# Order of the last norm, its root buffers and its stores, and the place of the table loads, in a two-layer hybrid backbone

### What is the reference?

```python
def rms_norm(x, g):
    xf = x.astype(jnp.float32)
    y = xf * lax.rsqrt(jnp.mean(xf * xf, axis=-1, keepdims=True) + EPS)
    return (y * g.astype(jnp.float32)).astype(x.dtype)

def swiglu(h, w1, w3, w2):
    return (jax.nn.silu(h @ w1) * (h @ w3)) @ w2

def reference(x, c, ctx, c_ctx, ...):
    cos, sin = axial_rope_tables(rows)
    for l in range(DEPTH):                      # DEPTH = 2, D_MODEL = 1024, SEQ = 2048, CTX_LEN = 256
        mod_lat = (jax.nn.silu(c) @ w_ada[l] + b_ada[l])[:, None, :]
        ...
        h_lat = rms_norm(x, norm1_g[l]) * (1.0 + sc1) + sh1
        y_lat, y_ctx = hybrid_mixer(h_lat, h_ctx, cos, sin, w_in[l], ...)
        x = x + g1 * y_lat
        h_lat = rms_norm(x, norm2_g[l]) * (1.0 + sc2) + sh2
        x = x + g2 * swiglu(h_lat, w_ffn1[l], w_ffn3[l], w_ffn2[l])
        ...                                     # the same for ctx, except in the last layer
    return rms_norm(x, final_g)
```

### What does the change do?

In the last norm the scaling of tile i is placed behind the evacuation of tile i+2 instead of tile i+1 (for the last two tiles: behind everything), the squares of a tile stand ahead of the root of the tile before, the root has two buffers in turn, with its wait moved by one tile, and each tile is stored in two halves of four chunks. At the start, SyncE waits until the third modulation piece has landed before it issues the rotary tables and what follows them.

```diff
-    rstdF, logF = AV(T5, (512,), F32), AV(T5 + 2048, (512,), F32)
+    rstdF, logF = [AV(T5 + i * 4096, (512,), F32) for i in range(2)], AV(T5 + 2048, (512,), F32)
@@ ScalarE
-                if i:
-                    w.wait_ge(d_y.sem, d_y.after(i * KD - 1))
-                e.activation(out=rstdF, in_=logF, func=AF.Exp, scale=-0.5).then_inc(*a_rstd.one())
+                if i >= 2:
+                    w.wait_ge(d_y.sem, d_y.after((i - 1) * KD - 1))
+                e.activation(out=rstdF[i % 2], in_=logF, func=AF.Exp, scale=-0.5).then_inc(*a_rstd.one())
...
                 if last and down and down[0] == len(GROUPS) - 1:
+                    last_squares(down[1])
                     if down[1]:
                         last_root(down[1] - 1)
-                    last_squares(down[1])
             if last:
                 last_root(len(LAT) - 1)
@@ VectorE
-                    e.scalar_tensor_tensor(out=XR[i][:, k, :], in0=XR[i][:, k, :], scalar=vT[:, fgr + k:fgr + k + 1], in1=rstdF, op0=ALU.mult, op1=ALU.mult).then_inc(*d_y.one())
+                    e.scalar_tensor_tensor(out=XR[i][:, k, :], in0=XR[i][:, k, :], scalar=vT[:, fgr + k:fgr + k + 1], in1=rstdF[i % 2], op0=ALU.mult, op1=ALU.mult).then_inc(*d_y.one())
...
-                    if last and gi == len(GROUPS) - 1 and i:
-                        last_scale(i - 1)
+                    if last and gi == len(GROUPS) - 1 and i >= 2:
+                        last_scale(i - 2)
             if last:
+                last_scale(len(LAT) - 2)
                 last_scale(len(LAT) - 1)
@@ SyncE
         e.dma_start(out=xin1(0), in_=x_tile(x_d, 0)).then_inc(*ld_xin.one())
+
+        w.wait_ge(ld_wa0[2].sem, ld_wa0[2].after(0))
         e.dma_start(out=ropec[:], in_=ropec_d).then_inc(*ld_ropec.one())
         e.dma_start(out=ropes[:], in_=ropes_d).then_inc(*ld_ropes.one())
...
         for ti, (t0, W) in enumerate(LAT):
-            w.wait_ge(d_y.sem, d_y.after(ti * KD + KD - 1))
-            e.dma_start(out=x_tile(out_d, ti), in_=XR[ti]).then_inc(*st_out.one())
-        w.wait_ge(st_out.sem, st_out.after(len(LAT) - 1))
+            for half in range(2):
+                ks = slice(half * KD // 2, (half + 1) * KD // 2)
+                w.wait_ge(d_y.sem, d_y.after(ti * KD + ks.stop - 1))
+                e.dma_start(out=x_tile(out_d, ti)[:, ks, :], in_=XR[ti][:, ks, :]).then_inc(*st_out.one())
+        w.wait_ge(st_out.sem, st_out.after(2 * len(LAT) - 1))
```

### What did one profiled run look like?

How to read it: one execution, slowest core, us unless ns; L and a number is a source line. 1 busy time by engine, 2 the same in 40 slices (tenths; PEclk the granted TensorE clock), 3 DMA queues, 4 the chain that set the end, 5 groups by cost and what they waited for, 6 DMA issues and landing times.

```text
span 2375.3 us, 38627 instructions; the slowest of 8 cores (2351.9 to 2375.3 us)
## 1 busy us (share of the span) xinstructions
PE 2150.1 (91%) x13964; PEld 926.4 (39%) x13964; DVE 1306.1 (55%) x1768; ACT 1090.8 (46%) x1396; POOL 179.6 (8%) x193
## 2 busy tenths in 40 slices
PE   1899788899899999999994999999989999999994
PEld 0345223232444545545541443222234344444441
DVE  1554677888455434434462555777764444444456
ACT  1464678889665111111103557999975611111113
POOL 2222000000200000000002230000010000000000
PEclk9999899999999999999997999999999999999997
DMA  9811665432543033031029102000027113303103
GB/s 170 148 54 19 108 99 90 91 64 63 168 130 54 1 54 53 2 54 26 2 107 206 72 18 54 28 28 28 29 98 191 22 32 54 54 1 54 27 1 142
DMA packets 90328, 160.00 MB, mean 67 GB/s; under 512 B 4248, under 2 KB 73376, under 8 KB 85792
## 3 DMA queue, kind: packets, MB, share of 16 engines
q0 software_dynamic: 77456, 73.93, 20.9%
q1 hardware_dynamic: 12688, 83.60, 10.3%
HBM read 213.48 MB, written 17.97 MB: 97 GB/s over the span
## 4 chain that ended last, share of the span: by engine, by line
PE 78%; ACT 7%; DMA 6%; issue 4%; DVE 4%; POOL 1%; ACTq 0%; DVEq 0%; SPq 0%; POOLq 0%; another core or an unknown queue 0%
PE ps L854 26%; PE ps L870 14%; PE ps L646 9%; PE ps L632 6%; PE ps L583 5%; PE ps L831 4%; PE ps L660 3%; PE ps L614 2%; ACT arena L1017 2%; DMA arena<-rcp 2%; DMA arena<-w_ada 2%; PE ps L595 2%; PE ps L543 1%; PE ps L606 1%; DMA rcp<-arena 1%
## 5 line engine op out<-in xcount | busy, mean ns | idle before, releaser
L854 PE MATMUL ps<-arena 128*128 128x512 bf16 (+1 forms) x3168 | 657.6, 368 | 10.2 <-ACT arena L1126 10.2
L1017 ACT ACTIVATE arena<-ps 128x1024 bf16<-128x1024 f32 x580 | 561.0, 1023 | 89.4 <-PE ps L632 87.1
L1126 ACT ACTIVATE arena<-ps 128x512 f32<-128x512 f32 (+1 forms) x198 | 113.0, 573 | 804.8 <-PE ps L854 804.8
L854 PEld LDWEIGHTS ps<-arena 128*128 128x128 bf16 x3168 | 310.1, 98 | 348.7 <-issue 14.5
L1410 DVE TENSOR_TENSOR arena<-ps,arena 128x512 bf16<-128x512 f32 (+1 forms) x198 | 130.5, 661 | 490.3 <-PE ps L854 478.2
L646 PE MATMUL ps<-arena 128*128 128x512 bf16 x1160 | 352.2, 391 | 5.0 <-DVE arena L1320 4.4
L870 PE MATMUL ps<-arena 128*128 128x512 bf16 (+1 forms) x1584 | 339.6, 369 | 12.1 <-DVE arena L1426 10.8
L1426 DVE SCALAR_TENSOR_TENSOR arena<-ps,s_modT,arena 128x512 f32<-128x512 f32 (+1 forms) x432 | 302.7, 719 | 42.9 <-PE ps L870 13.3
L1314 DVE SCALAR_TENSOR_TENSOR arena<-arena,s_vT 128x1024 f32<-128x1024 bf16 (+1 forms) x300 | 317.3, 1117 | 0.0
L632 PE MATMUL ps<-arena 64*128 64x256 bf16 x2320 | 231.3, 278 | 38.9 <-ACT arena L1017 35.8
L870 PEld LDWEIGHTS ps<-arena 128*128 128x128 bf16 x1584 | 153.2, 98 | 189.2 <-issue 28.9
(11 more groups left out here) (110 smaller groups left out, 1474.2 us busy)
## 6 DMA issues: line engine op xcount, KB each, us to landing
arena<-w_ffn POOLq DMA_DIRECT2D x30, 1024.0 KB, 14.9
arena<-w_ada POOLq DMA_DIRECT2D x24, 1024.0 KB, 9.7
arena<-rcp SPq DMA_DIRECT2D x34, 512.0 KB, 3.8
arena<-xT SPq DMA_DIRECT2D x8, 2048.0 KB, 13.5
arena<-xs SPq DMA_DIRECT2D x8, 2048.0 KB, 13.1
arena<-w_in POOLq DMA_DIRECT2D x18, 512.0 KB, 47.4
arena<-dft SPq DMA_DIRECT2D x6, 1453.5 KB, 11.7
xs<-arena SPq DMA_DIRECT2D x4, 2048.0 KB, 7.2
```

Source lines behind the costliest of these rows:

```text
L854: ins = e.matmul(u.ap[:, 0:W], lhsT=wb[:, k, jj * 128:(jj + 1) * 128], rhs=h2T[:, k, t0:t0 + W], start=(k == 0), stop=(k == KD - 1))
L1017: e.activation(out=Ebufs[n_s % NE], in_=ps.pair(u.bank), func=AF.Exp, scale=0.125).then_inc(u.emptied, 1)
L1126: e.activation(out=sgs[n_u % 2][:, 0:W], in_=u.ap[:, 0:W], func=AF.Silu).then_inc(u.emptied, 1)
```

### What were the times without the change?

| what | value |
|---|---|
| time, median of 3 runs | 2373.32 us (2370.37 to 2373.37) |
| the profiled execution's own time | 2376.83 us |
| its span, slowest core (core 3) | 2375.3 us |
| spans of the other cores | 2351.9 to 2370.7 us |
| mean granted TensorE clock, all cores | 0.970 to 0.975 |
| busy PE / DVE / ACT / POOL | 2150.1 / 1306.1 / 1090.8 / 179.6 us |
| PE busy in the first and the last fortieth of the span | one tenth and four tenths |
| chain that ended last | PE 78%, ACT 7%, DMA 6%, issue 4%, DVE 4% |
| L1426, evacuation of a down product (DVE) | x432, mean 719 ns |
| L1410, gate product (DVE) | x198, mean 661 ns |
| L1126, silu (ACT) | x198, mean 573 ns |

### Did it help?

New time over old: 0.9945, so faster.

| what | before | after |
|---|---|---|
| time, median of 4 runs | 2372.27 us | 2357.79 us (2355.82 to 2362.45) |
| ratio to before, 95% interval | | 0.9945 [0.9932, 0.9957] |
| profiled execution: its own time / span, slowest core | 2376.83 / 2375.3 us | 2362.45 / 2360.9 us |
| second tile's evacuation (last group) to the end of the last scaling, all cores | 53.8 to 54.1 us | 44.65 us |
| last scaling to the end of the span, mean of eight cores | 7.5 us | 5.4 us |

By the ratio the kernel is faster by 0.55%, 13.0 us of 2372.27 (10.2 to 16.1 us by the interval); the two medians alone differ by 14.5 us. The forecast was 2362.7 us, 10.6 us less than before. Some executions run slower as a whole, with the cores of one die at a lower granted clock, and the times and ratios here leave those out.

A forecast was written before the change was run, and what follows sets the result against it. The prediction took VectorE to carry the last 50 us, idling for ScalarE's roots. It summed 8.6 us from VectorE's order, 2 us from half stores and nothing at the start to 10.6 us: 2362.7 us, range 2358.5 to 2368.5.

The forecast's parts named there:

- its waits for ScalarE's root go away: Last norm: scalings no longer idle 2.8 to 4.2 us each for roots; VectorE ends near 2359.2, 8.6 us earlier.
- The third evacuation: Last group, VectorE: waits only for last up products and one gate product, starting at 2326.8 instead of 2329.38 us.
- the six blocks of evacuations and scalings: VectorE from the third evacuation on: six blocks without a wait, 5.4 us each, 32.4 us, ending near 2359.2.
- The last two roots: ScalarE, last norm: they come before 2348 and 2354 us, when VectorE wants them.
- The store in halves: Program's end: 1 MB behind the last scaling lands in about 4.5 us, not 6.9; counted as 2 us.
- At the start nothing was counted: Modulation pieces may land sooner, but the projection already waits for w_in, bytes ahead unchanged; 0 us counted.
- the feared loss: Start: late tables and earlier next x tile hold up the projection over 12 us, giving 2376 us; slower 0.03.

### Why was the prediction right?

The main cause of the 13 us is the order of the last norm on VectorE and ScalarE, with the half stores behind it. With the end of the program alone changed the kernel took 2362.5 us against 2374.8, ratio 0.9943 [0.9924, 0.9961], which within the intervals is the ratio of the whole change, 0.9945 [0.9932, 0.9957]. With the order alone, each tile stored in one piece and the rotary tables issued at once, the ratio was 0.9966 [0.9952, 0.9980], some 8.1 us; the traces give 8.5 us for it, 9.3 us from the order less 0.8 us that the stores then take longer.

The forecast was 10.6 us, to 2362.7 us. The gain came out somewhat larger: the median of 2357.79 us lies 0.7 us below the range given (2358.5 to 2368.5), while the ratio applied to the 2373.32 us that the forecast started from gives 2360.3 us, inside it.

- VectorE carries the end, and its waits for ScalarE's root go away. This was forecast at 8.6 us and held: from the start of the second tile's evacuation to the end of the last scaling all eight cores took 53.8 to 54.1 us before and 44.65 us after, 9.3 us less. The third evacuation was forecast 12.9 us behind the second and came at 12.8; the six blocks of evacuations and scalings from there, forecast at 32.4 us, took 31.85 on the slowest core, because successive blocks start 5.3 us apart and not 5.4. The last two roots were ready before VectorE wanted them, as forecast.
- Two edits share it. With the scalings put back to one tile behind the evacuation the stretch took 49.6 us, 5.0 more; with the root put back ahead of the squares it took 48.6 us, 4.0 more. The prediction credited both in one sum and didn't split it. It let the third evacuation wait only for TensorE's up products and a gate product, and never named the silu that the gate product also needs. Before, VectorE's scaling and that silu held it up almost equally, and with either edit taken back it again came 15.4 to 15.5 us behind the second; only both together bring the 12.8 us. What the order of squares saves is visible in the trace: before, the squares of the second tile, 4.25 us, stood between the root of the first tile and the last tile's silu; now the silu is done 0.9 us before TensorE's last up product. The two root buffers were never taken back alone, so their part of the 9.3 us isn't known.
- The store in halves was counted at 2 us and gave 2.1: from the last scaling to the end of the span the cores took 7.5 us before and 5.4 after, on average. The number hit closer than its parts. Landing was forecast to shorten from 6.9 to 4.5 us, 2.4 less, and some 0.4 of that was taken off on the view that stores following each other every 5.4 us are nearly as fast as they can move. With each tile stored in one piece in the new order the remainder was 8.3 us, so the halves gave 2.9 us and the closer stores cost 0.8; both parts were larger than counted, and that they offset each other is luck.
- At the start nothing was counted, on the step that the projection already waits for w_in and the bytes ahead of it stay the same. This holds only in part. The traces show the first projection product starting 4.0 us sooner with the rotary tables held back, and a product 25 us later 1.2 us sooner; the rest is given back in waits for w_in, 2.6 us against 0.25 as a mean of the eight cores, and 5.0 and 5.5 us against 0.5 on the slowest cores of the two kernels looked at. The step rested on a wait of 0.5 us on one core; in the same profile five of the eight cores did not wait for w_in there at all, so it did not bound them. The size of what is left at the end isn't settled: with the wait ahead of the tables alone the ratio was 0.9988 [0.9970, 1.0006], which holds both 0 and 2 us. The same interval rules out the feared loss, late tables and the next x tile holding up the projection by over 12 us.

By the traces the end gives 9.3 + 2.1 = 11.4 us and the start about 1; the forecast sum was 10.6 us. The measured 13.0 us has an interval of 10.2 to 16.1 us, so no further cause is called for. Beyond the start, each core reaches the last group at a time that differs by up to 26 us between the cores of one profile, and the metric takes the slowest of eight; a difference of 1 us at the start can't be followed through that.

### What carries over to other kernels?

When an engine in program order idles ahead of each step of a pipeline for another engine's answer, move the step that needs the answer one turn further back, and look on the answering engine for work that others wait for: here each of the two edits alone left about half of the 9.3 us on the table, because two engines held up the same step almost equally. A last store is worth splitting when it lies bare behind the last computation (2.9 us here); that the stores move closer together takes part of it back (0.8 us). Holding a load back to clear the way for another was worth, by these traces, only the slack behind the next load in line; read that slack on all cores, since one core's wait of 0.5 us did not stand for the rest.

### What did the runs show of the hardware?

- The load of ScalarE's table took 1.28 us, and the first function behind it began 1.29 to 1.30 us after the load did (in the changed kernel load at 2317.31, Ln at 2318.60, and load at 2320.03, silu at 2321.32; before, load at 2319.23, Ln at 2320.53). The Trainium skill (ScalarE: Activation LUTs, "What ACT_TABLE_LOAD costs") gives about 1283 ns for the load and a further drain of about 1380 ns; the load agrees, and the drain does not show in these rows: the Exp ahead of the second load ends at 2320.01, and the silu follows that load at once.
- Whole stores of 2 MB issued 5.3 us apart at the end left 8.3 us behind the last scaling (mean of eight cores), while before, issued 9.6 us apart at the end, they left 7.5 us; on the slowest cores a store of 2 MB landed in 7.3 us at the median there and in 6.9 us before.
